# Weight splits beside attention in halves, and a reordered last low part, in a hybrid attention and expert block

**Trace summary.** The page is one execution under the profiler, slowest core; times in us unless marked ns, Lnnn a source line. Parts: engine busy times, 40 slices in busy tenths (PEclk is TensorE's granted clock), DMA queues, the critical chain, the costliest instruction groups (busy, mean ns, idle before and its releaser), DMA issues.

```text
span 1064.3 us, 12462 instructions
## 1 busy us (share of the span) xinstructions
PE 966.9 (91%) x5027; PEld 593.1 (56%) x5027; DVE 432.3 (41%) x763; ACT 315.1 (30%) x589; POOL 38.0 (4%) x30
## 2 busy tenths in 40 slices
PE   5999899997999999999998299999998989899884
PEld 4889677775777888888876133333333333333222
DVE  3632466678773233334522603232332232323224
ACT  4723456655664232334332001010100000100004
POOL 0190000000000000000000000000000000000000
PEclk9999999999999999999999599999999999989998
DMA  9432121112200723232296899999999999999993
GB/s 296 144 107 71 43 78 26 43 57 80 80 2 1 198 81 119 79 107 91 79 403 291 337 379 427 427 427 426 428 427 429 429 427 430 426 429 427 429 424 127
DMA packets 55896, 258.93 MB, mean 243 GB/s; under 512 B 4365, under 2 KB 33450, under 8 KB 43050
## 3 DMA queue, kind: packets, MB, share of 16 engines
q1 hardware_dynamic: 54410, 253.56, 60.3%
q0 software_dynamic: 1152, 4.19, 1.0%
q10 hardware_dynamic: 288, 0.53, 0.2%
HBM read 254.08 MB, written 4.19 MB: 243 GB/s over the span
## 4 chain that ended last, share of the span: by engine, by line
PE 71%; DMA 17%; DVE 6%; ACT 3%; issue 2%; SPq 1%; ACTq 0%; DVEq 0%; POOLq 0%
PE bank L1337 13%; DMA gu_w<-in_w_up 12%; PE bank L1054 11%; PE bank L1056 11%; PE bank L1055 11%; PE bank L1372 8%; DMA down_w<-in_w_down 2%; PE bank L1097 2%; PE bank L1131 2%; PE bank L1088 2%; PE bank L1316 2%; PE bank L1184 1%; PE bank L1185 1%; PE bank L1186 1%; PE bank L1068 1%
## 5 line engine op out<-in xcount | busy, mean ns | idle before, releaser
L1337 PE MATMUL bank<-gu_w,xs_t 128*64 128x512 f32 x1024 | 236.0, 608 | 11.6 <-DMA gu_w<-in_w_gate 10.5
L1337 PEld LDWEIGHTS bank<-gu_w,xs_t 128*64 128x64 f32 x1024 | 71.5, 139 | 159.0 <-issue 139.2
L1434 DVE TENSOR_TENSOR w_lo<-w_raw,w_hi 128x512 fp32r<-128x512 f32 (+4 forms) x77 | 98.3, 1279 | 124.6 <-ACT w_hi L802 124.6
L1054 PE MATMUL bank<-nt_hi,w_hi 128*128 128x512 f32 x336 | 134.9, 401 | 3.7 <-DVE w_lo L1434 3.4
L1056 PE MATMUL bank<-nt_hi,w_lo 128*128 128x512 f32 x336 | 131.3, 391 | 0.0
L1055 PE MATMUL bank<-nt_lo,w_hi 128*128 128x512 f32 x336 | 131.2, 390 | 0.0
L1372 PE MATMUL bank<-down_w,hidden_t 128*64 128x512 f32 x464 | 107.0, 612 | 8.4 <-ACT hidden_t L999 5.9
L1698 DVE TENSOR_TENSOR h_tok<-bank,h_tok 128x512 f32<-128x512 f32 x120 | 74.4, 683 | 25.7 <-PE bank L1316 25.7
L802 ACT ACTIVATE w_hi<-w_raw 128x512 fp32r<-128x512 f32 (+4 forms) x77 | 81.8, 1065 | 9.3 <-PE bank L1186 6.4
L1054 PEld LDWEIGHTS bank<-nt_hi,w_hi 128*128 128x128 f32 x336 | 63.3, 188 | 23.1 <-issue 9.5
L1372 PEld LDWEIGHTS bank<-down_w,hidden_t 128*64 128x64 f32 x464 | 33.1, 140 | 72.2 <-issue 63.5
(11 more groups left out here) (269 smaller groups left out, 1349.9 us busy)
## 6 DMA issues: line engine op xcount, KB each, us to landing
gu_w<-in_w_up SPq DMA_DIRECT2D x32, 2048.0 KB, 30.0
gu_w<-in_w_gate SPq DMA_DIRECT2D x31, 2048.0 KB, 28.7
down_w<-in_w_down SPq DMA_DIRECT2D x29, 2048.0 KB, 21.4
w_raw<-in_w_in SPq DMA_DIRECT2D x22, 1024.0 KB, 5.0
w_raw<-in_w_mem_kv SPq DMA_DIRECT2D x4, 1024.0 KB, 9.2
w_raw<-in_w_out SPq DMA_DIRECT2D x4, 1024.0 KB, 5.0
last_down<-in_w_down_last SPq DMA_DIRECT2D x4, 1024.0 KB, 22.5
x_tok<-in_x SPq DMA_DIRECT2D x4, 512.0 KB, 11.3
```

The lines of the kernel that those rows point to most:

```text
L1054: pe.matmul(ps, l_hi, r_hi, start=(k == 0), stop=False)
L1337: last = pe.matmul(bank[m][CAP * hf:CAP * hf + CAP, :], xs_t[:, 4 * c + k, rows], gu_w[i][2 * m + c][:, k, HALF * hf:HALF * hf + HALF], st ...
L1434: dve.tensor_tensor(w_lo[j % 2][:, part], w_raw[j % 2][:, part], w_hi[j % 2][:, part].bitcast(F32), ALU.subtract).then_inc(w_lo_ready, end ...
```

**Old kernel.**

| stretch, us | what runs there | TensorE busy, us | VectorE busy, us | ScalarE busy, us | DMA share |
|---|---|---|---|---|---|
| 130 to 157 | neighbourhood units | 26.04 of 27 | 17.38 | 15.14 | 0.25 |
| 157 to 185 | neighbourhood units | 28.00 of 28 | 19.11 | 18.12 | 0.07 |
| 185 to 213 | neighbourhood units | 27.77 of 28 | 17.44 | 18.81 | 0.16 |
| 213 to 246 | memory units | 32.19 of 33 | 26.50 | 19.97 | 0.21 |
| 246 to 271 | rotary parts, first latent units | 20.10 of 25 | 18.91 | 11.84 | 0.27 |
| 271 to 282 | latent units with splits | 10.33 of 11 | 7.49 | 9.05 | 0.01 |
| 282 to 330 | latent units without splits | 46.94 of 48 | 35.22 | 30.30 | 0.07 |
| 330 to 533 | output projections | 203.00 of 203 | 75.15 | 68.93 | 0.32 |
| 533 to 1039 | experts | 447.41 of 506 | 151.02 | 54.89 | 0.98 |
| 1039 to 1064 | last result and final norm | 11.37 of 25 | 12.35 | 11.87 | 0.34 |

**Computes.**

```python
z = rmsnorm(h, g_mix) @ w_in                       # q, k, v, latents, q_mem, gates
y_na  = neighbourhood_attention(q_na, k_na, v_na)  # 8 heads of 64, window 8 x 16
y_mla = latent_attention(rmsnorm(c_q) @ w_uq, rmsnorm(c_kv) @ w_ukv, rope(k_rope))
y_mem = memory_attention(q_mem, rmsnorm(mem) @ w_mem_kv)
h = x + (sum(sigmoid(gate[b]) * (y[b] @ w_o[b]) for b in branches)) @ w_out
n = rmsnorm(h, g_ffn)
g, idx = top_k(softmax(n @ w_router + b_router).T, 64)
y = (silu(n[idx] @ w_gate) * (n[idx] @ w_up)) @ w_down * g
out = rmsnorm(h.at[idx].add(y), g_final)
```

**Change tried.** Two edits. Beside attention each job's split is queued as two halves, on two units, instead of four quarters on four. In the end, VectorE takes the low part of the last expert's second half (`ye2_lo`) behind two of the four products with the final gain (`gain_first_half`) instead of behind all four.

```diff
                 if any(later[0] == "unit" for later in steps[n + 1:n + 6]):
-                    queued = [("split", st[1] + 2, q, q + 1) for q in range(QUARTERS)]
+                    queued = [("split", st[1] + 2, q, q + 2) for q in range(0, QUARTERS, 2)]
                 else:
                     ordered.append(("split", st[1] + 2, 0, QUARTERS))
...
             dve.wait_ge(fin_g_in, 32)
-            for t in range(TB):
+            for t in range(2):
                 gain_first_half(t)
             dve.wait_ge(y_hi_ready, N_EXP + 1)
             dve.scalar_tensor_tensor(ye2_lo[:], bank[5][:], slot_gain[:, N_EXP - 1:N_EXP], ye2_hi[:].bitcast(F32),
                                      ALU.mult, ALU.subtract).then_inc(y_ready, 1)
+            for t in range(2, TB):
+                gain_first_half(t)
             dve.wait_ge(fin_sq, TB)
```

**Estimate beforehand.** TensorE was taken to bound the kernel nearly everywhere where splits move. Gains of 0.3 + 0.3 + 0.4 + 0.3 = 1.3 us of 1069.94 gave a forecast of 1068.5 us, range 1065.8 to 1070.6.

**Outcome.** Change in run time: -0.37%.

The changed kernel takes 1064.53 us (median of 20 runs, 1062.63 to 1068.02) against 1068.28 us for the kernel before in the same rounds. The ratio is 0.9963 with a 95% interval of 0.9953 to 0.9972, so it is faster by 3.95 us (1068.28 x 0.0037), or 3.0 to 5.0 us by the interval.

The account below looks back on a forecast made before the run.

Parts of the forecast that it names:

- I give those stretches 0.3 us in all: Where splits move beside attention and TensorE has almost no idle time (157 to 246 us): saved fixed cost, 0.3 us won.
- The gap before the latent key products: TensorE's 4.82 us gap: first key product 2.8 us earlier, but value products wait for a VectorE copy; 0.3 us won.
- The latent units with splits: In the latent units that have splits, the table leaves 0.67 us to win; 0.4 us was taken.
- its way to a slower kernel: Doubled splits delay softmax maxima by 0.6 us on four steps without TensorE slack: about 1072.3 us; slower had chance 0.11.
- The end: Last expert's low part moves up 0.8 us, but two gain products then follow it; next addition gains 0.3 us.

**Why the prediction was wrong.**

It said 1068.5 us (its sum of 1.3 us gives 1068.6), most likely within 0.2%, with a range down to 1065.8. Measured were 1064.53 us, faster by 3.95 us of 1068.28 (0.37%): the right direction, but three times the size, outside the range, and with the likeliest outcome named wrongly. Part of the distance to the range is the starting point: it counted from 1069.94 us, the median of three runs, and the 20 runs of the kernel before gave 1068.28. That the direction was right was luck: without the two waits below, which it didn't look at, the traces show a loss of 0.7 to 0.9 us (1.2 to 1.3 lost at the later weights, 0.45 won at the end).

**The cause.** The gain is the end of two waits of TensorE, 2.49 us at 120 us and 0.96 us at 131 us, for the low parts of the first two latent query weights. Each of these jobs has only three attention units ahead of its use, and four quarters on one unit each don't fit: the last ones were put behind a softmax step on VectorE that itself waits 5.52 us for TensorE, or right at the point of need. Two halves on two units are done in time. With halves for these two weights alone, the kernel took 1065.36 against 1067.20 us (ratio 0.9977, 0.9968 to 0.9986), and its trace was 3.8 us ahead of the kernel before by 167 us and kept it. With halves for all the other weights, the ratio was 1.0006 (0.9994 to 1.0019) and both waits stood. With the four quarters of each of the two weights put in the places of the two halves, the ratio was 0.9977 again: the place in the order counts, not the number of instructions.

**The step that failed: "I give those stretches 0.3 us in all".** This was the term for all places where splits move beside attention and TensorE was taken to have no idle time. The stretches it looked at began at 157 us, and its table at 130 us. The waits stand at 120 and 131 us, in the neighbourhood units' first stretch, where TensorE was busy 15.55 of 19 us (113 to 132 us) before and 19.00 of 19 after, and they were worth 3.8 us. The second wait is the 0.96 us that the table's first row (26.04 of 27 us) leaves idle. The page of before named them: 3.7 us idle ahead of the main projection's products, 3.4 of it ended by a low part. The rule it used for its other gap, that a flushed quarter delays the next job's first product, fits here too, and wasn't applied to the jobs in front. In the stretches that it did look at, 1.0 us was won, between 212 and 246 us.

**The gap before the latent key products.** It said that the first key product would move up 2.8 us, that a copy on VectorE would hold the following memory value products back, and that 0.3 us would be left. The mechanism held: the product's wait fell from 4.82 to 1.76 us, the value products then waited 4.03 us, and counted from the last product ahead of the gap they started 0.45 us earlier (9.06 instead of 9.51 us behind it). The size was off behind their start. TensorE's granted clock dropped to 1.2 GHz, half of full speed, behind the long wait in either kernel: before, on the key products (0.50 from 251.6 to 254.6 us), so that it lies ahead of the value products' start; after, on the value products themselves (0.50 from 253.5 to 256.8 us), which took 5.37 instead of 3.59 us. So 1.3 us was lost here in place of 0.3 won. With halves for all weights but the first two, a win of 1.1 us through the memory units turned into a loss of 0.2 us once these products were done.

**The latent units with splits.** It took 0.4 us won. In the traces 1.0 us was lost: from 271 to 282 us TensorE was busy 8.96 of 11 us instead of 10.33. A half of 1.05 us on ScalarE and 1.23 us on VectorE stands between two softmax steps, and TensorE waits 1.21 us for probabilities behind it. The prediction had this delay of softmax steps by the doubled splits as its way to a slower kernel; here it came true, on a smaller scale.

**The end.** It took 0.3 us; the traces show 0.45 us. The low part moved up 0.83 us (from 2.40 to 1.57 us after the first gain product's start), where it had said 0.8, and the two gain products behind it ate nearly half of that, as it said.

**The sum.** By the traces 3.8 us won at the first two weights, 1.2 to 1.3 us lost at the later ones, 0.45 us won at the end: 3.0 us, the lower end of the measured 3.0 to 5.0 us. The change without the later halves fits it, with 1063.39 us beside 1064.67 for the whole change, though these two differ by less than their intervals settle. The times agree with the traces only roughly: halves for the first two weights alone gave 2.5 us (1.5 to 3.4) where the trace has 3.8. That the rest of the 3.95 us is scatter between runs is likely, but wasn't shown.

**What to carry to other kernels.**

When work is spread over steps ahead of its use, count the steps that each job really has: pieces that don't fit land at the point of need, or behind a step that waits for the engine they should feed. Read every wait for the thing that is being moved, from the first use on, before turning to the largest gap; the page's list of groups names what ended the idle time. A larger piece is good where there is too little room and bad where two softmax steps stand close together, so one size for all jobs is a compromise.

**What was not expected.**

TensorE's granted clock made the two waits look larger in the trace than they were worth. In the windows view (length, then busy us and counts of TensorE, its weight loads, VectorE, ScalarE and GpSimd, then granted clock, DMA share and GB/s) the kernel before has a slow piece at 113 to 132 us:

```profile
113.00:132.00 19.00, 15.55 (x90) 11.87 (x89) 8.91 (x22) 8.70 (x22) 0.00 (x0) 0.91 0.17 56
156.00:166.00 10.00, 10.00 (x71) 8.34 (x70) 5.32 (x16) 8.03 (x18) 0.00 (x0) 1.00 0.19 52
```

The kernel after has it at 156 to 166 us instead:

```profile
113.00:132.00 19.00, 19.00 (x121) 15.28 (x120) 10.15 (x22) 9.19 (x22) 0.00 (x0) 1.00 0.28 85
156.00:166.00 10.00, 10.00 (x61) 7.69 (x62) 3.29 (x12) 6.71 (x17) 0.00 (x0) 0.83 0.15 44
```

Before, the clock dropped behind the wait of 2.49 us (0.51 of full speed from 121.9 to 125.2 us). After, it dropped behind 24 products of one column each, which took 2.74 us from 155.02 us on (0.55 from 157.5 to 161 us); before, the same 24 products passed at the full clock. Either drop costs 1.5 us: the changed kernel's lead over the kernel before, at the same product, falls from 5.26 us at 133 us to 3.78 us at 167 us. With the end alone reordered, the kernel has the waits, and yet no drop at 113 to 132 us but one at 156 to 166:

```profile
113.00:132.00 19.00, 15.56 (x102) 12.36 (x99) 9.71 (x23) 8.83 (x23) 0.00 (x0) 1.00 0.18 56
156.00:166.00 10.00, 10.00 (x64) 7.95 (x63) 4.51 (x13) 6.93 (x14) 0.00 (x0) 0.83 0.18 52
```

In each of the eight traces a drop came at exactly one of these two places, so a lead read between them can be off by 1.5 us.

The Trainium skill (TensorE: Matmul & The Clock Gate, section "Wait — 56ns, not 53.3ns?") gives 426.7 ns from start to start for 512 columns at the lower clock and 215.7 ns at the higher. The key products between the memory and the latent units are 0.43 us apart before (from 252.44 to 252.87 us), which agrees, and the same two 0.22 us after (from 247.03 to 247.25 us). From the second key product on it is 0.22 to 0.24 us after, a little above the second figure, and the measured spacing is what counts here.
